# The first weight chunk and the state in four parts, the state on ScalarE's DMA queue, and a later load of the square-root table

**Profile.** One profiled execution on the slowest core, in us unless ns is written; L12 is line 12 of the kernel. 1 busy time (PEld: TensorE's weight loads), 2 busy tenths in 40 slices (PEclk: granted clock), 3 DMA queues, 4 the chain that ended last, 5 costly groups with the idle time before them and its releaser, 6 DMA issues.

```text
span 2088.5 us, 35023 instructions
## 1 busy us (share of the span) xinstructions
PE 2062.4 (99%) x14950; PEld 1766.4 (85%) x14950; DVE 1256.4 (60%) x1841; ACT 809.4 (39%) x1183; POOL 56.9 (3%) x58
## 2 busy tenths in 40 slices
PE   8999999999999999999999999999999999999998
PEld 8986899998888888867788888888888888889998
DVE  6766765766565536776755655465454446867665
ACT  6433543553222234356532222343222234365444
POOL 0000300000000000310000000000000000200000
PEclk9999999999999999999999999999999999999999
DMA  8627755454344324310333543233354325415543
GB/s 340 220 97 255 251 189 185 169 184 142 126 166 149 127 84 129 108 61 1 122 129 121 188 148 119 84 142 121 126 187 151 119 83 134 149 62 182 181 171 113
DMA packets 95676, 303.35 MB, mean 145 GB/s; under 512 B 14384, under 2 KB 53680, under 8 KB 74800
## 3 DMA queue, kind: packets, MB, share of 16 engines
q1 hardware_dynamic: 95536, 301.34, 42.1%
HBM read 300.26 MB, written 1.05 MB: 144 GB/s over the span
## 4 chain that ended last, share of the span: by engine, by line
PE 90%; DVE 6%; ACT 2%; issue 1%; DMA 1%; SPq 0%; ACTq 0%; DVEq 0%
PE ps L544 25%; PE ps L546 25%; PE ps L545 25%; DVE w_lo L531 2%; PE ps L2634 2%; PE ps L2371 1%; PE ps L2679 1%; PE ps L2699 1%; DVE a_lo L1655 1%; PE ps L576 1%; ACT a_hi L1504 1%; DMA raw<-in_w_in 1%; DVE nrm L1666 0%; PE ps L749 0%; ACT w_hi L525 0%
## 5 line engine op out<-in xcount | busy, mean ns | idle before, releaser
L544 PE MATMUL ps<-a_hi,w_hi 128*128 128x512 f32 (+2 forms) x2136 | 729.9, 342 | 3.3 <-DVE w_lo L531 1.9
L545 PE MATMUL ps<-a_lo,w_hi 128*128 128x512 f32 (+2 forms) x2136 | 725.3, 340 | 0.0
L546 PE MATMUL ps<-a_hi,w_lo 128*128 128x512 f32 (+2 forms) x2136 | 725.2, 340 | 0.0
L531 DVE TENSOR_TENSOR w_lo<-raw,w_hi 128x2048 fp32r<-128x2048 f32 (+1 forms) x227 | 468.2, 2065 | 121.0 <-ACT w_hi L525 120.5
L525 ACT ACTIVATE w_hi<-raw 128x2048 fp32r<-128x2048 f32 (+1 forms) x227 | 387.5, 1712 | 181.3 <-PE ps L546 170.7
L544 PEld LDWEIGHTS ps<-a_hi,w_hi 128*128 128x128 f32 x2136 | 404.5, 189 | 53.8 <-issue 7.0
L546 PEld LDWEIGHTS ps<-a_hi,w_lo 128*128 128x128 f32 x2136 | 404.5, 189 | 44.5
L545 PEld LDWEIGHTS ps<-a_lo,w_hi 128*128 128x128 f32 x2136 | 404.6, 189 | 43.7
L544 PE MATMUL ps<-ff_hi,w_hi 128*128 128x512 f32 (+1 forms) x880 | 306.5, 348 | 0.6 <-DVE ff_lo L1153 0.3
L545 PE MATMUL ps<-ff_lo,w_hi 128*128 128x512 f32 (+1 forms) x880 | 305.1, 347 | 0.0
L546 PE MATMUL ps<-ff_hi,w_lo 128*128 128x512 f32 (+1 forms) x880 | 305.0, 347 | 0.0
(11 more groups left out here) (457 smaller groups left out, 1947.1 us busy)
## 6 DMA issues: line engine op xcount, KB each, us to landing
raw<-in_w_gu SPq DMA_DIRECT2D x110, 1024.0 KB, 4.9
raw<-in_w_dn SPq DMA_DIRECT2D x80, 704.0 KB, 4.1
raw<-in_w_ada SPq DMA_DIRECT2D x36, 1024.0 KB, 5.7
row_w<-in_w_ada SPq DMA_DIRECT2D x72, 512.0 KB, 5.9
raw<-in_w_in SPq DMA_DIRECT2D x24, 1024.0 KB, 6.0
raw<-in_w_out SPq DMA_DIRECT2D x12, 1024.0 KB, 4.9
direct<-in_w_cmp SPq DMA_DIRECT2D x4, 1024.0 KB, 8.7
raw<-in_w_in SPq DMA_DIRECT2D x4, 512.0 KB, 7.7
```

The source lines that it names most:

```text
L531: nc.vector.tensor_tensor(w_lo[slot][:, cols], raw[b][:, cols], w_hi[slot][:, cols].bitcast(F32), ALU.subtract).then_inc(lo_ready if done ...
L544: nc.tensor.matmul(banks[m], w1, a1, start=start and k == 0, stop=False)
L545: nc.tensor.matmul(banks[m], w1, a2, start=False, stop=False)
L546: last = nc.tensor.matmul(banks[m], w2, a1, start=False, stop=stop and k == pr.kt - 1)
```

**Starting point.**

| what | us |
|---|---|
| time, median of 3 (2090.31 to 2090.72) | 2090.39 |
| the profiled execution: its own time | 2089.81 |
| its span | 2088.5 |
| PE busy | 2062.4 (99%) |
| DVE busy | 1256.4 (60%) |
| ACT busy | 809.4 (39%) |

**Task.**

```python
def rms_norm(x, g):
    xf = x.astype(jnp.float32)
    y = xf * lax.rsqrt(jnp.mean(xf * xf, axis=-1, keepdims=True) + NORM_EPS)
    return (y * g.astype(jnp.float32)).astype(x.dtype)

def first_block(x, ...):
    h = x
    for l in range(DEPTH):
        xn = rms_norm(h, norm_mix[l])
        proj = xn @ w_in[l]          # 1024 x 3128, then two mixers
        ...
```

**Change tried.** The first chunk `raw[0]` and the state's 256 columns of `h` come in four parts each instead of two; the split, the gain products and the waits of chunk 0 follow in quarters (chunk 1 stays in halves). The four parts of `h` are issued from ScalarE's queue, ahead of its first instruction. SyncE issues the first part of the chunk before the vectors. The dummy square root that loads ScalarE's table moves from the start to behind chunk 0's split and gain products, ahead of chunk 1's split.

```diff
@@ -27,6 +27,7 @@
 NEG = -1e30
 RING = 3
 HEAD_K = KT // 2
+HEADS = 4
 SUMS_AT, SPREAD_AT = 1, 3
 FIRST_SUMS_AT, FIRST_SPREAD_AT = 3, 6
 WHOLE_SUMS_AT, WHOLE_SPREAD_AT = 4, 7
@@ -425,9 +426,9 @@
         return vecs[rows, o:o + n]
 
 
-    x_loaded = [sem(f"x_loaded{i}") for i in range(2)]
+    x_loaded = [sem(f"x_loaded{i}") for i in range(HEADS)]
     vecs_loaded = sem("vecs_loaded")
-    head_landed = [sem(f"head_landed{i}") for i in range(2)]
+    head_landed = [sem(f"head_landed{i}") for i in range(HEADS)]
     head_hi = sem("head_hi")
     in_hi = sem("in_hi")
     in_lo = sem("in_lo")
@@ -812,14 +813,14 @@
 
         for k in range(KT):
             pe.wait_ge(in_lo, k + 1)
-            if k == 0:
-                pe.wait_ge(head_lo, 1)
-            if k == HEAD_K:
+            if k == KT - KT // HEADS:
                 pe.wait_ge(lo_ready, 1)
+            elif k % (KT // HEADS) == 0:
+                pe.wait_ge(head_lo, k // (KT // HEADS) + 1)
             for m in range(2):
                 last = products_of(0, m, k)
         last.then_inc(chunk_mult, 1)
-        pe.wait_ge(head_lo, 2)
+        pe.wait_ge(head_lo, HEADS)
         for m in range(2):
             for k in range(KT):
                 second(m, k)
@@ -1506,23 +1507,29 @@
                 else:
                     nc.scalar.activation(a_hi[:, k, c], nrm_tile(key, k)[:, c], ACT.Copy).then_inc(ahi_ready, 1)
 
-    def act_half(act, c, half):
-
-        cols = slice(CH // 2 * half, CH // 2 * (half + 1))
-        act.wait_ge(landed[c] if half else head_landed[c], 16)
-        nc.scalar.activation(w_hi[c][:, cols], raw[c][:, cols], ACT.Copy).then_inc(hi_ready if half else head_hi, 1)
+    def head_part(c, n):
+
+        size = CH // (2 if c else HEADS)
+        return slice(size * n, size * (n + 1)), n == CH // size - 1
+
+    def act_head(act, c, n):
+
+        cols, last = head_part(c, n)
+        act.wait_ge(landed[c] if last else head_landed[HEADS - 1 if c else n], 16)
+        nc.scalar.activation(w_hi[c][:, cols], raw[c][:, cols], ACT.Copy).then_inc(hi_ready if last else head_hi, 1)
 
     def act_root(act):
 
         pr = products[0]
-        for half in range(2):
-            act_half(act, 0, half)
-            act.wait_ge(x_loaded[half], 16)
-            for k in range(HEAD_K * half, HEAD_K * (half + 1)):
+        for n in range(HEADS):
+            act_head(act, 0, n)
+            act.wait_ge(x_loaded[n], 16)
+            for k in range(KT // HEADS * n, KT // HEADS * (n + 1)):
                 nc.scalar.activation(a_hi[:, k, 0:S], h[:, k, 0:S], ACT.Copy,
                                      scale=gain("mix", k, 0)).then_inc(in_hi, 1)
-        for half in range(2):
-            act_half(act, 1, half)
+        nc.scalar.activation(warm[:], eps[:, 0:1], ACT.Sqrt)
+        for n in range(2):
+            act_head(act, 1, n)
         for k in range(KT):
             wait(act, sq_added, k - RING + 1)
             nc.scalar.activation(gu[k % RING][:, 0:S], h[:, k, 0:S], ACT.Square).then_inc(sq_ready, 1)
@@ -1530,27 +1537,27 @@
         act.wait_ge(ms_ready, 1)
         nc.scalar.activation(sd[:, 0:2], ps[7][:, 0:2], ACT.Sqrt, bias=eps[:, 0:1]).then_inc(sd_ready, 1)
 
-    def dve_half(dve, c, half):
-
-        cols = slice(CH // 2 * half, CH // 2 * (half + 1))
-        dve.wait_ge(hi_ready if half else head_hi, c + 1)
+    def dve_head(dve, c, n):
+
+        cols, last = head_part(c, n)
+        dve.wait_ge(hi_ready if last else head_hi, c + 1 if last else HEADS * c + n + 1 - c)
         nc.vector.tensor_tensor(w_lo[c][:, cols], raw[c][:, cols], w_hi[c][:, cols].bitcast(F32),
-                                ALU.subtract).then_inc(lo_ready if half else head_lo, 1)
+                                ALU.subtract).then_inc(lo_ready if last else head_lo, 1)
 
     def dve_root(dve, step):
 
         pr = products[0]
         nc.vector.memset(silu_g[:, 0:S], 0.0).then_inc(sq_cleared, 1)
         nc.vector.tensor_scalar(unshift[:], vcol("mu", 0, 15), -1.0, 1.0, ALU.mult, ALU.add).then_inc(unshift_ready, 1)
-        for half in range(2):
-            dve_half(dve, 0, half)
-            for k in range(HEAD_K * half, HEAD_K * (half + 1)):
+        for n in range(HEADS):
+            dve_head(dve, 0, n)
+            for k in range(KT // HEADS * n, KT // HEADS * (n + 1)):
                 dve.wait_ge(in_hi, k + 1)
                 nc.vector.scalar_tensor_tensor(a_lo[:, k, 0:S], h[:, k, 0:S], gain("mix", k, 0),
                                                a_hi[:, k, 0:S].bitcast(F32), ALU.mult,
                                                ALU.subtract).then_inc(in_lo, 1)
-        for half in range(2):
-            dve_half(dve, 1, half)
+        for n in range(2):
+            dve_head(dve, 1, n)
         dve.wait_ge(sq_cleared, 1)
         for k in range(KT):
             add_square(dve, "mix", k, gu[k % RING], S)
@@ -3413,13 +3420,14 @@
 
     @block.sync
     def _(sp):
-        first, n = products[0], CH // 2
+        first, n = products[0], CH // HEADS
+        sp.dma_start(raw[0][:, 0:n], source(first, 0)[:, 0:n]).then_inc(head_landed[0], 16)
         sp.dma_start(vecs[:], dram["vecs"]).then_inc(vecs_loaded, 16)
-        sp.dma_start(raw[0][:, 0:n], source(first, 0)[:, 0:n]).then_inc(head_landed[0], 16)
-        sp.dma_start(h[:, 0:HEAD_K, 0:S], dram["x"][:, 0:HEAD_K, 0:S]).then_inc(x_loaded[0], 16)
-        sp.dma_start(raw[0][:, n:CH], source(first, 0)[:, n:CH]).then_inc(landed[0], 16)
-        sp.dma_start(h[:, HEAD_K:KT, 0:S], dram["x"][:, HEAD_K:KT, 0:S]).then_inc(x_loaded[1], 16)
-        sp.dma_start(raw[1][:, 0:n], source(first, 1)[:, 0:n]).then_inc(head_landed[1], 16)
+        for p in range(1, HEADS):
+            sp.dma_start(raw[0][:, p * n:(p + 1) * n], source(first, 0)[:, p * n:(p + 1) * n]).then_inc(
+                landed[0] if p == HEADS - 1 else head_landed[p], 16)
+        n = CH // 2
+        sp.dma_start(raw[1][:, 0:n], source(first, 1)[:, 0:n]).then_inc(head_landed[HEADS - 1], 16)
         sp.dma_start(raw[1][:, n:CH], source(first, 1)[:, n:CH]).then_inc(landed[1], 16)
         sp.dma_start(consts[:, 0:2 * P], dram["consts"][:, 0:2 * P]).then_inc(consts_loaded, 16)
 
@@ -3517,12 +3525,14 @@
 
     @block.scalar
     def _(act):
+        for p in range(HEADS):
+            ks = slice(KT // HEADS * p, KT // HEADS * (p + 1))
+            act.dma_start(h[:, ks, 0:S], dram["x"][:, ks, 0:S]).then_inc(x_loaded[p], 16)
         act.wait_ge(silu_c_cleared, 1)
         nc.scalar.activation(warm_silu[:], eps[:, 0:1], ACT.Silu)
         act.wait_ge(vecs_loaded, 16)
         nc.scalar.activation(silu_c[:, :, 0:2], vcol("c", 0, 16).rearrange("p (k w) -> p k w", w=2),
                              ACT.Silu).then_inc(silu_c_ready, 1)
-        nc.scalar.activation(warm[:], eps[:, 0:1], ACT.Sqrt)
         drained = 0
         for kind, x in flow:
             if kind == "norm":
```

**Forecast.** The bound was TensorE's wait for the third chunk's low part, with 0.38 us of slack. ScalarE's chain ending about 0.6 us later, less the slack, added 0.2 us: 2090.6 us, range 2089.2 to 2091.9 us.

**After the run.** The edit hardly moved the run time (+0.14%).

| | before | after |
|---|---|---|
| median of 22 executions, us | 2089.68 | 2092.18 |
| lowest to highest, us | 2086.31 to 2094.74 | 2089.93 to 2094.64 |
| profiled execution, us | 2089.81 | 2092.47 |
| its span, us | 2088.5 | 2091.2 |

The kernel before was timed anew beside the changed one. The ratio is 1.0014 with a 95% interval of 1.0008 to 1.0019: the change makes the kernel slower by 1.7 to 4.0 us. That lies within 0.2%, as forecast, and above the stated range.

A forecast was written before the change was run, and what follows sets the result against it.

The forecast's parts named there:

- within 0.2%: Whole kernel: the time stays within 0.2% of the kernel before, chance 0.93; faster by more 0.03, slower by more 0.04.
- the stated range: Whole kernel: predicted time between 2089.2 and 2091.9 us, around 2090.6 us.
- the table load: ScalarE's chain before the second chunk's split: the square-root table costs 1.28 us there, the dummy root some 0.2 us more.
- the state's landing: Start of ScalarE's chain: the state's last part lands at 10.50 us as before, since both kernels bring the same bytes first.
- The sum: ScalarE's chain ends about 0.6 us later, less 0.38 us of slack: +0.2 us, giving 2090.6 us.
- a branch for a state that comes 1 us later: State's transfers on two queues: if they bring it 1 us later, the kernel takes 2091.6 us.
- TensorE's earlier start: First matmul 2.5 us earlier, but at most 0.38 us won, as the third chunk waits for its low part.
- The terms of ScalarE's chain: ScalarE before the second chunk's split: two products fewer, -0.85 us; table 1.28 us; dummy root some 0.2 us.
- The start on TensorE: First matmul, after a quarter of the chunk instead of a half: at about 6.3 us, 2.5 us earlier.
- The tail that was named: New TensorE gaps drop it to the early pace twice, 2.1 us each, plus 0.6 us delay: about 2095.2 us; slower, chance 0.04.

**Why the prediction was right on the table load and wrong on the state's landing.**

**The main cause.** The changed kernel is 1.7 to 4.0 us slower because ScalarE begins the split of the second weight chunk 2.51 us later, at 14.62 us instead of 12.11. Of this the state's late landing is +1.79 us (its last part is taken up at 12.29 us instead of 10.50), the square-root table load, now inside this chain, is +1.40 us, and two gain products in place of four are -0.68 us. The delay goes through VectorE's sums of squares into the third chunk's low part (ends at 25.08 us instead of 22.58), which had been ready only 0.38 us before TensorE wanted it; TensorE takes up that chunk 2.18 us late, and the last instruction of VectorE begins 2.65 us late. With the table load alone put back to the start, the split began at 13.21 us and the kernel took 2090.92 us; with the state alone back on SyncE's queue, the last part was taken up at 10.95 us and the split began at 13.28 us (2091.53 us); with the state on ScalarE's queue and the late table load put into the old kernel, its halves kept, the split began at 15.66 us and the kernel took 2093.76 us against 2089.30. The times of the two runs that put one thing back are not clear of the noise (ratios to the kernel before of 1.0006, interval 0.9997 to 1.0015, and 1.0008, 0.9999 to 1.0017); it is the traces that show the two delays. Putting both back did not by itself win the time back: with the four parts kept the kernel then took 2091.06 us against 2089.26, for a reason of its own that is told below.

**The step that failed.** The prediction took the state's last landing as unmoved, at 10.50 us, because both kernels bring the same bytes before it. They do not: 2.8 MB had been moved by 10.50 us before, 3.6 MB by the landing at 12.27 us after. On ScalarE's queue the state no longer has its place in SyncE's order, ahead of the second chunk; it shares the DMA engines with that chunk's transfers. When SyncE was made to hold the second chunk back until the state had landed, the last part was there by 10.16 us on the very same queue of ScalarE's, 2.1 us sooner, with 2.3 MB moved. The Trainium skill says as much on its page "DMA: Bandwidth & Descriptors", section "Issuing engines are not separate DMA queues": transfers issued by the scalar and sync engines end up on the same 16 DMA engines and interleave, and issuing from several engines saves only issue time. The traces agree: the last part is taken up at 10.50 us in SyncE's order and at 12.29 us beside it, and lands by 10.16 us with the second chunk held back. The sum, which had a slowdown of 0.2 us, had a branch for a state that comes 1 us later, 2091.6 us; with the measured 1.79 us it gives 2090.6 + 1.8 = 2092.4 us, beside the 2092.18 us measured. That this is so close is in part luck: the sum started from 2090.39 us, and the kernel before took 2089.68 us when it was timed beside the changed one. As a difference the sum gives 2.0 us, and 2.5 us were measured.

**What held.** The prediction said that TensorE's earlier start is worth nothing, because the third chunk's low part had been ready only 0.38 us before TensorE took it up. That held: TensorE started 0.90 us earlier and paused 1.18 and 1.40 us later on. The terms of ScalarE's chain were about right: -0.85 us foreseen for the products against -0.68 measured, 1.28 + 0.2 us for the table against 1.40. On that load the Trainium skill's page "ScalarE: Activation LUTs", section "What ACT_TABLE_LOAD costs", gives about 1.28 us and about 1.38 us more for a drain, 2.66 us in all; the trace shows the 1.28 us and has no room for such a drain, 1.40 us from the end of the products to the split with the dummy root included, and the measurement decides.

**A size that was off without harm.** The start on TensorE was foreseen at 6.3 us and came at 7.92. The vectors, now behind the first chunk part and beside the state, were waited for until 6.01 us (2.3 us from issue to landing before, 4.8 after), and ScalarE's program wants them ahead of its first split.

**The tail that was named.** A fall of TensorE's pace after a new pause (0.21 us from product to product in place of 0.12) was foreseen only as a far case, twice 2.1 us. In the profiled execution of the changed kernel it does not occur: products are spaced 0.12 us on both sides of both pauses. In four variants it does. With the four parts kept, the state on SyncE's queue, the vectors loaded first and the table load at the start, a pause of 1.58 us was followed by 3.40 us at a granted clock of 0.50, and TensorE came to the small products behind the third chunk at 30.62 us, 1.62 us later than in the kernel before; with TensorE's first product held back in that variant, so that the pause vanished, the clock read 1.00 in that stretch and TensorE was 1.14 us ahead, from a start 1.41 us later (2089.53 us against 2089.30 for the kernel before). Whether some of the timed executions of the changed kernel had such a stretch is open, since only one was profiled. Their mean granted clock lies between 0.996 and 0.999, and 0.001 of the span is 2.1 us; so they differ in it, but where in the span is not on record. It need not be at the start: both kernels have a later stretch at about half the clock (0.51 from 187.50 to 194.50 us before, 0.53 from 189.20 to 196.20 us after). What decides whether the clock falls after a pause is open too, for the length of the pause does not: 1.40 us was not followed by such a stretch in the changed kernel, 1.41 us was in the old kernel with the state on ScalarE's queue and the late table load.

**What to carry to other kernels.**

Before moving a transfer to another engine's queue, ask which later bytes it stood ahead of: the move saves issue time and gives up the place in line (here 1.79 us for a state of 1 MB). Take a table load out of idle time only into other idle time; in a chain with 0.38 us of slack nearly all of its 1.40 us shows (with the load moved back, TensorE took up the third chunk 1.27 us earlier). And when a start is pulled forward, follow the next waits behind it: an early start that ends in a pause can cost the clock, and one that is held back to run without a pause can end earlier (29.48 us against 30.62 at the same point, from a start at 8.97 us against 7.56).

**What the runs showed that I had not expected.**

In four variants a pause of TensorE before the sums of squares (1.41 to 1.72 us) was followed, not at once but some 0.7 to 1.5 us after its end, by a stretch of 3.2 to 3.4 us with products of 128 x 256 at 0.21 us instead of 0.12. The granted clock of that stretch was 0.50 or 0.51 (1.2 GHz) in all four. In one of them TensorE's start was then held back so that the pause vanished; the slow stretch vanished too, and TensorE was 1.14 us ahead behind it. In the first stretch of every kernel the products have the same spacing of 0.21 us, yet the granted clock reads 1.00 there (8.82 to 13.67 us before, 7.92 to 12.14 us after); so at the start the slow pace shows in the spacing and not in the clock's column.

Quarters also made the issue itself a term: with the state in four parts on SyncE's queue and the vectors loaded first, nine transfers ahead of the second chunk in place of five moved that chunk's issue from 3.16 to 5.38 us, and its first half was there only at 12.60 us, when ScalarE had been idle for 0.35 us.
